# Transposes of the inner values in the arms of the next up product, rotating banks for the modulation vectors, last norms one tile later

## The chip, the core and the metric

One core of a Trainium2 chip runs the whole kernel in one launch. The metric is the device time of that launch in microseconds (us). The kernel before took 1029.82 us (median of three runs, 1028.65 to 1041.63).

The names of engines are those of the profile: PE (TensorE: products and transposes, from SBUF into PSUM), PEld (its weight loads), DVE (VectorE), ACT (ScalarE), POOL (GpSimd) and SP (SyncE, which here only issues transfers). Each engine has a sequencer that reads its instructions in order, works out the branches, loops and register values itself, and hands the others on to the engine. PSUM has eight banks of 128 x 512 words of float32.

## The reference

The reference is one step of a two-layer network for 128 context tokens and 256 latent tokens, in float32. The 384 rows are three tiles of 128. A layer does this:

```
shift1, scale1, gate1, shift2, scale2, gate2 = modulation(silu(cond) @ w_mod + b_mod)
h = LN(x) * (1 + scale1) + shift1
u = h @ w_in                           # 1024 x 3072; neighbourhood attention, short convolution,
                                       # differential attention from its columns
x = LN(ALPHA * x + gate1 * (concat(A, B, C) @ w_out)) * ln1_g + ln1_b
h = LN(x) * (1 + scale2) + shift2
scores = sigmoid(h @ w_router)         # 16 experts; best group of 4, top 2 inside it
hid = silu(h @ w1[e]) * (h @ w3[e])    # "up": 1024 x 256, twice, for the tokens of expert e
y = sum over the token's two experts of gate * (hid @ w2[e])   # "down": 256 x 1024
x = LN(ALPHA * x + gate2 * y) * ln2_g + ln2_b
```

The modulation vectors differ for context and latents. Outputs are x of both groups and the context's new keys and values.

## The kernel before, in words

**Order of work.** Each engine has its own program, written by hand, with a loop over the two layers. Engines meet at semaphores: an instruction waits until a counter has reached a value. In a layer come the projections (lines L467, L515, L518), 24 attention steps, the output projection (L603), the first norm and the router, the table of experts, the expert blocks, and the last norms.

**Banks.** `psum_plan` gives every product of the projections and the attention a slot: A, B, C (two banks each, the scores), D (transposed probabilities, the modulation vectors, transposed head outputs `mixT`) and E (head outputs). `claim` makes PE wait until the slot's last user has been read; `read_out` says that one has been. An attention step i on PE is: the scores of step i+2, the transposes of the probabilities of step i, the values of step i-1. After the values of steps 2, 5, 8 and 11, `mod_vector` (L481, 32 matmuls with the weights moving) makes one more vector; `pe.drain()` ends it (L474), and DVE adds the bias (`mod_out`, L1186 and L1188). In three cases of four the transposes `mixT` of an earlier head follow directly.

**Expert blocks.** The tokens that chose an expert are packed into blocks of 128 slots, or of 64 where no more are left (a half block). Weights of four experts lie in a ring of four buffers, which SP fills (L409 up, L412 down). How many blocks each expert has is known only on the chip, so PE reads a code per expert into a register and branches on it. `rest` is the loop over the blocks of one expert, and block i in it is, on PE:

1. `tokens_T`: transposes of the next block's tokens (L634), copied out by ACT (L1061);
2. the down product of the block before (L686 full, L697 half), copied and stored by ACT (L1098, L1103);
3. the transposes of the block's inner values, `hidden_T_full` (two, L673) or `hidden_T_half` (one, L678), which wait for DVE's last operation on them (L1591), and which ACT copies (L1082);
4. where the expert has another block, its up product (L656 full, L665 half). Otherwise the loop ends, and `places` of the next expert branches, waits for that expert's weights and calls its up product through `up_first` and `up_block`.

The inner values come from the up product by ACT (exponential, L1071) and four operations of DVE (L1584, L1586, L1588, L1591). While these run, PE does steps 1 and 2. POOL gathers the tokens two blocks ahead.

**Last norms.** For each tile t, DVE joins the two experts' rows (`combine`: L1603, L1604, L1337, L1161, L1167, L1168). POOL then takes the root (L1651), and DVE's `gain_bias` applies it (L1345 waits only for the mean and variance, L1350 for the root). In the first layer `pre_stats` follows (L1173, L1177), inside an `If` for each tile. In the last layer ACT stores x when the tile is done (L1148).

## Time and profile before

| | us |
|---|---|
| runs | 1028.65, 1029.82, 1041.63 (median 1029.82) |
| the profiled execution's own time | 1021.09 |
| its span | 1019.2 |
| PE busy in the span | 809.7 (79%) |
| DVE, ACT, POOL busy | 355.4, 213.8, 105.8 |
| expert blocks, layer 0 and 1 | about 354 to 504 and 836 to 978 |
| attention steps, layer 0 and 1 | about 175 to 254 and 675 to 751 |
| last norms, layer 0 and 1 | 514 to 545 and 988 to 1015 |

A row of the timeline says when an instruction (or a run of equal ones) began, how long it took, and in brackets how long its engine had been idle before it and what ended that. "issue" means that nothing the profile shows ended it: the sequencer had not handed the instruction over yet. Branches and register operations have no rows, so the time they take shows only as such idle time.

### The profile page before, as it was taken

What the parts mean: (1) busy time and instruction counts of PE and PEld (TensorE: products, weight loads), DVE (VectorE), ACT (ScalarE), POOL (GpSimd) and SP (SyncE); (2) the same over time, 40 slices, a digit from 0 to 9 for tenths busy, and PEclk for the clock granted to TensorE, in tenths of its full rate; (3) what the DMA queues carried; (4) which work ended last, traced back from release to release, by engine and by line L of the source; (5) the groups of instructions that cost most, each with busy time, mean ns of one, the idle gap of its engine ahead of it and who ended that gap; (6) DMA issues with size and microseconds to landing.
All of it is one profiled execution on the core that took longest, in us unless ns stands there. A gap on an engine that the chain in (4) does not pass through costs nothing.

```text
span 1019.2 us, 14213 instructions
## 1 busy us (share of the span) xinstructions
PE 809.7 (79%) x4124; PEld 527.4 (52%) x4125; DVE 355.4 (35%) x808; ACT 213.8 (21%) x513; POOL 105.8 (10%) x157
## 2 busy tenths in 40 slices
PE   3799999888995788989409999987899667899820
PEld 2675555554874644545208655555478654445400
DVE  1101203545475521212174011235527672122227
ACT  0320011445001122212124001044420102222210
POOL 0310000000010101102034000001000101001021
PEclk9899999979996899999759999999999678999965
DMA  9962297485244799798184422228520459973241
GB/s 378 381 251 83 83 377 283 181 326 207 83 166 164 304 415 425 272 424 285 47 329 194 161 87 98 83 98 331 208 83 1 145 191 414 421 319 123 82 144 63
DMA packets 39510, 221.89 MB, mean 218 GB/s; under 512 B 4976, under 2 KB 5808, under 8 KB 22544
## 3 DMA queue, kind: packets, MB, share of 16 engines
q1 hardware_dynamic: 19008, 155.50, 38.8%
q0 software_dynamic: 11952, 49.17, 13.2%
q10 hardware_dynamic: 8480, 16.33, 4.4%
q8 instruction: 39, 0.64, 0.3%
q14 instruction: 31, 0.25, 0.1%
HBM read 193.65 MB, written 27.33 MB: 217 GB/s over the span
## 4 chain that ended last, share of the span: by engine, by line
PE 61%; issue 10%; DVE 10%; PEld 6%; DMA 5%; ACT 2%; PEldq 2%; POOL 2%; ACTq 1%; SPq 0%; DVEq 0%; POOLq 0%
PE psum L518 18%; PE psum L656 7%; PE psum L515 7%; PE psum L665 6%; PE psum L603 4%; PE psum L686 3%; PEld psum L603 3%; DMA big<-in_weights 3%; PE psum L697 3%; PE psum L467 2%; PE psum L634 2%; PE psum L623 2%; PE psum L481 2%; PE psum L647 1%; POOL shared L1757 1%
## 5 line engine op out<-in xcount | busy, mean ns | idle before, releaser
L518 PE MATMUL psum<-big 128*128 128x384 f32 x576 | 191.1, 488 | 2.1 <-issue 2.1
L518 PEld LDWEIGHTS psum<-big 128*128 128x128 f32 x576 | 108.6, 190 | 76.0 <-issue 6.5
L665 PE MATMUL psum<-big,shared 128*64 128x256 f32 x576 | 70.8, 401 | 20.9 <-issue 18.5
L603 PE MATMUL psum<-big 128*128 128x256 f32 x384 | 83.9, 380 | 2.0 <-ACT big L1000 1.8
L1584 DVE TENSOR_SCALAR shared<-shared 128x128 f32<-128x128 f32 (+1 forms) x28 | 7.0, 251 | 208.3 <-ACT shared L1071 208.3
L603 PEld LDWEIGHTS psum<-big 128*128 128x128 f32 x384 | 72.8, 190 | 12.8 <-issue 3.2
L656 PE MATMUL psum<-big,shared 128*128 128x512 f32 x160 | 71.1, 597 | 8.5 <-issue 8.5
L515 PE MATMUL psum<-big 128*128 128x256 f32 x288 | 69.8, 404 | 8.2 <-DMA big<-in_weights 4.5
L467 PE MATMUL psum<-const,big 128*128 128x128 f32 x160 | 31.3, 308 | 47.2 <-ACT big L885 27.8
L665 PEld LDWEIGHTS psum<-big,shared 128*64 128x64 f32 x576 | 47.0, 145 | 41.2 <-issue 26.1
L481 PE MATMUL psum<-big,condT 128*32 128x256 f32 x768 | 51.5, 405 | 20.7 <-DMA big<-in_weights 15.9
L515 PEld LDWEIGHTS psum<-big 128*128 128x128 f32 x288 | 57.8, 204 | 18.8 <-issue 6.9
L467 PEld LDWEIGHTS psum<-const,big 128*128 128x128 f32 x160 | 19.6, 162 | 71.3 <-issue 61.3
L1254 DVE TENSOR_TENSOR wide<-psum,const 128x256 f32<-128x256 f32 x16 | 6.8, 424 | 133.8 <-PE psum L530 133.8
L656 PEld LDWEIGHTS psum<-big,shared 128*128 128x128 f32 x160 | 29.6, 190 | 43.8 <-issue 43.8
L481 PEld LDWEIGHTS psum<-big,condT 128*32 128x32 f32 x768 | 31.4, 117 | 37.7 <-issue 26.5
L697 PE MATMUL psum<-big,shared 128*64 128x512 f32 x144 | 40.6, 691 | 6.4 <-ACT shared L1082 5.7
L969 ACT ACTIVATE big<-psum,mxs 128x384 f32<-128x384 f32 (+1 forms) x72 | 36.0, 506 | 9.3 <-issue 6.0
L913 ACT ACTIVATE shared<-psum 128x384 f32<-128x384 f32 x24 | 11.8, 490 | 121.6 <-PE psum L518 63.0
L686 PE MATMUL psum<-big,shared 128*128 128x512 f32 x80 | 36.0, 593 | 0.0
L1586 DVE RECIPROCAL shared<-shared 128x128 f32<-128x128 f32 (+1 forms) x28 | 34.7, 1239 | 1.0
L1061 ACT ACTIVATE shared<-psum 128x1024 f32<-128x1024 f32 x28 | 28.7, 1024 | 25.4 <-PE psum L634 25.3
(242 smaller groups left out, 937.4 us busy)
## 6 DMA issues: line engine op xcount, KB each, us to landing
big<-in_weights SPq DMA_DIRECT2D x80, 1024.0 KB, 7.0
big<-in_experts SPq DMA_DIRECT2D x22, 2048.0 KB, 15.8
big<-in_experts SPq DMA_DIRECT2D x22, 1024.0 KB, 12.0
moe_rows<-ln_b POOLq DMA_DIRECT2D x3, 3584.0 KB, 26.6
moe_rows<-shared ACTq DMA_DIRECT2D x20, 256.0 KB, 5.1
moe_rows<-shared ACTq DMA_DIRECT2D x36, 128.0 KB, 7.5
ln_b<-in_ln POOLq DMA_DIRECT2D x4, 1024.0 KB, 6.4
gate_b<-mod_rows POOLq DMA_DIRECT2D x4, 1024.0 KB, 6.8
```

Of the source, the lines that this page charges most:

```text
L467: ins = pe.transpose(out[:, k * P:(k + 1) * P], src(k), ident)
L481: ins = pe.matmul(out[32 * g:32 * g + 32, :], condT[:, k, :], w[n][:, k, :], start=(k == 0), stop=(k == KC - 1), skip_group_check=True)
L515: ins = pe.matmul(bank(name)[:, 0:256], hT[:, k, part * P:(part + 1) * P], w[piece][:, k, :], start=(k == 0), stop=(k == KC - 1))
L518: ins = pe.matmul(bank(name)[:, 0:T], w[piece][:, k, part * P:(part + 1) * P], hT[:, k, :], start=(k == 0), stop=(k == KC - 1))
L603: ins = pe.matmul(y[:, 256 * n:256 * n + 256], mix[:, k, t * P:(t + 1) * P], w[:, k, :], start=(k == 0), stop=(k == KC - 1), skip_group_ch ...
L656: ins = pe.matmul(psD, xT[:, k * P:(k + 1) * P], w[:, 2 * DE * k:2 * DE * k + 2 * DE], start=(k == 0), stop=(k == KC - 1))
L665: ins = pe.matmul(psD[HALF * j:HALF * j + HALF, 0:DE], xT[:, k * P:k * P + HALF], w[:, 2 * DE * k + DE * j:2 * DE * k + DE * j + DE], star ...
L686: ins = pe.matmul(psC[:, 512 * n:512 * n + 512], hidT[:, k * P:(k + 1) * P], w[:, UP + D * k + 512 * n:UP + D * k + 512 * n + 512], start= ...
L697: ins = pe.matmul(psC[HALF * n:HALF * n + HALF, 0:512], hidT[:, HALF * k:HALF * k + HALF], w[:, UP + D * k + 512 * n:UP + D * k + 512 * n ...
L969: ins = act.activation(probs[:, i % 3, m, 0:nk], src, ACT.Exp, bias=mxs[:, i % 3, m:m + 1], accum_out=rsum[:, i % 3, m:m + 1])
L1061: act.activation(xT, psA, copy).then_inc(xT_ready, 1)
L1586: dve.reciprocal(gate, gate).then_inc(silu_step, 1)
```

## The change

**PE, expert blocks.** `hidden_T` always makes two transposes, also for a half block, where the second one's result is not read. It has moved out of `rest` into `up_next`, which takes the place of `up_first` and `up_block`: the branches are worked out first, and in the chosen arm stand the transposes, then the wait for the next expert's weights, then the up product. For the last block it stands ahead of the last down product.

**Banks.** The modulation vectors leave D and take their turn in A, B, C between the scores.

**DVE, last norms.** One `If` now encloses all three tiles. Its first arm holds what the first layer did before; in the last layer's arm tile t's `gain_bias` comes after tile t+1's `combine`.

```diff
@@ psum_plan
-    mixes = 0
+    mixes, scored = 0, 2
     for i, (kind, h, t) in enumerate(STEPS):
         if i + 2 < N_STEPS:
-            jobs.append((("score", i + 2), "ABC"[(i + 2) % 3]))
+            jobs.append((("score", i + 2), "ABC"[scored % 3]))
+            scored += 1
         jobs.append((("probT", i), "D"))
...
             if last == "da" and u == 2:
-                jobs.append((("mod", 2 + g), "D"))
+                jobs.append((("mod", 2 + g), "ABC"[scored % 3]))
+                scored += 1
@@ block.tensor
-            def hidden_T_full(i):
+            def hidden_T(i):
                 pe.wait_ge(hid_ready, i + 1)
                 for k in range(2):
                     ins = pe.transpose(psB[:, k * P:(k + 1) * P], hid[:, k * P:(k + 1) * P], ident)
                 ins.then_inc(hidT_full, 1)
-
-            def hidden_T_half(i):
-                pe.wait_ge(hid_ready, i + 1)
-                pe.transpose(psB[:, 0:P], hid[:, 0:P], ident).then_inc(hidT_full, 1)
...
-            def up_first(L, turn, q, i, left):
-
-                pe.wait_ge(up_in[q % BUFS], (L * (E // BUFS) + turn + q // BUFS) * 16 + 16)
-                up_block(L, q % BUFS, i, left)
-
-            def up_block(L, q, i, left):
+            def up_next(L, q, i, left, weights):
+
                 with pe.If(left > 0):
+                    hidden_T(i - 1)
+                    if weights is not None:
+                        pe.wait_ge(up_in[q], weights)
                     up_full_block(L, i, expert_buffer(q))
                 with pe.Else():
+                    hidden_T(i - 1)
+                    if weights is not None:
+                        pe.wait_ge(up_in[q], weights)
                     up_half_block(L, i, expert_buffer(q))
                 stop_here(pe, "pe")
@@ rest
-                    with pe.If(full_blocks - j > 0):
-                        hidden_T_full(i)
-                    with pe.Else():
-                        hidden_T_half(i)
                     with pe.If(blocks - j > 1):
-                        up_block(L, q, i + 1, full_blocks - j - 1)
+                        up_next(L, q, i + 1, full_blocks - j - 1, None)
@@ places
                 with pe.If(code // 4 % 4 > 0):
-                    up_first(L, turn, q, code // 256, code // 16 % 4)
+                    up_next(L, q % BUFS, code // 256, code // 16 % 4,
+                            (L * (E // BUFS) + turn + q // BUFS) * 16 + 16)
...
                 with pe.Else():
+                    hidden_T(code // 256 - 1)
                     down_before(L, turn, q, code)
@@ block.vector, last norms
-                for t in range(TILES):
-                    combine(t)
-                    gain_bias(t, 9 + t)
-                    with dve.If(L < DEPTH - 1):
+                stop_here(dve, "dve")
+                with dve.If(L < DEPTH - 1):
+                    for t in range(TILES):
+                        combine(t)
+                        gain_bias(t, 9 + t)
                         pre_stats(t, L + 1)
+                    stop_here(dve, "dve")
+                with dve.Else():
+                    restart()
+                    combine(0)
+                    for t in range(1, TILES):
+                        combine(t)
+                        gain_bias(t - 1, 8 + t)
+                    gain_bias(TILES - 1, 8 + TILES)
```

PE between a block's down product and the next up product, same expert, before (the first branch chooses the form of the transposes, L673 for a full block and L678 for a half one; L749 asks for another block, L727 chooses the form of the up product L656):

```order
L745 COMPARE_AND_BRANCH
L673 MATMUL psum<-const,shared 128x128 [waits hid_ready]
L673 MATMUL psum<-const,shared 128x128
L745 UNCONDITIONAL_BRANCH
L678 MATMUL psum<-const,shared 128x128 [waits hid_ready]
L747 UNCONDITIONAL_BRANCH
L749 ISA
L749 COMPARE_AND_BRANCH
L727 REGISTER_ALU
L727 COMPARE_AND_BRANCH
L653 REGISTER_ALU
L656 MATMUL psum<-big,shared 128x512 [waits hid_ready,xT_ready]
```

The same place now (L745 asks for another block, L721 chooses the arm, L675 are the transposes, L658 the up product):

```order
L745 COMPARE_AND_BRANCH
L721 ISA
L721 COMPARE_AND_BRANCH
L675 MATMUL psum<-const,shared 128x128 [waits hid_ready]
L675 MATMUL psum<-const,shared 128x128
L655 REGISTER_ALU
L658 MATMUL psum<-big,shared 128x512 [waits hid_ready,xT_ready]
```

Three branches stood ahead of the up product, two of them behind the transposes' wait; two stand there now, both ahead of the wait.

PE where the expert has no more blocks, before, from the loop's end (behind the transposes) to the next expert's up product:

```order
L736 REGISTER_ALU
L736 COMPARE_AND_BRANCH
L755 ISA
L755 COMPARE_AND_BRANCH
L723 ISA
L727 ISA [waits up_in1]
L727 COMPARE_AND_BRANCH
L653 ISA
L656 MATMUL psum<-big,shared 128x512 [waits hid_ready,xT_ready]
```

And now:

```order
L736 REGISTER_ALU
L736 COMPARE_AND_BRANCH
L751 ISA
L751 COMPARE_AND_BRANCH
L721 ISA
L721 COMPARE_AND_BRANCH
L673 REGISTER_ALU
L675 MATMUL psum<-const,shared 128x128 [waits hid_ready]
L675 MATMUL psum<-const,shared 128x128
L724 ISA
L655 ISA [waits up_in1]
L658 MATMUL psum<-big,shared 128x512 [waits hid_ready,xT_ready]
```

All three branches that stood between the transposes and the up product now stand ahead of the transposes, and the wait for the weights stands behind the last branch instead of ahead of it.

DVE, from the first tile's `gain_bias` to the second tile's `combine`, before:

```order
L1344 REGISTER_ALU
L1345 SCALAR_TENSOR_TENSOR x<-x,mv,ln_b 128x1024 [waits stats_ready]
L1350 SCALAR_TENSOR_TENSOR x<-x,lnv,ln_b 128x1024 [waits rstd_ready,dve_done]
L1624 COMPARE_AND_BRANCH [waits dve_done]
L1173 BN_STATS stats<-x 128x6 x2
L1175 ISA
L1177 BN_AGGR mv<-stats 128x2 [waits pre_half]
L1624 UNCONDITIONAL_BRANCH
L1601 REGISTER_ALU
L1603 SCALAR_TENSOR_TENSOR shared<-shared,gates 128x1024 [waits pick_in3,first_gated]
```

The last layer's arm now, from the second tile's `combine` to the first tile's `gain_bias`:

```order
L1603 REGISTER_ALU
L1605 SCALAR_TENSOR_TENSOR shared<-shared,gates 128x1024 [waits pick_in3,first_gated]
L1606 TENSOR_TENSOR shared<-shared,gate_b 128x1024 [waits dve_done]
L1339 SCALAR_TENSOR_TENSOR x<-x,shared 128x1024 [waits dve_done]
L1163 BN_STATS stats<-x 128x6 [waits dve_done] x2
L1169 BN_AGGR mv<-stats 128x2 [waits dve_done]
L1170 TENSOR_SCALAR lnv<-mv 128x1 [waits dve_done]
L1346 REGISTER_ALU
L1347 SCALAR_TENSOR_TENSOR x<-x,mv,ln_b 128x1024 [waits stats_ready]
L1352 SCALAR_TENSOR_TENSOR x<-x,lnv,ln_b 128x1024 [waits rstd_ready,dve_done]
```

The branch is gone from between two tiles, and the six operations of the next tile's `combine` stand between a tile's statistics and the operation that needs POOL's root.

## Rows read from the trace of the kernel before

**Rows 1.** The page: the span.
```profile
span 1019.2 us, 14213 instructions
```
**Rows 2.** Waits of PE, 340 to 510: total us, times, longest.
```profile
PE psum L665 <- issue: 9.0, 6, 2.5
PE psum L656 <- issue: 6.0, 5, 1.7
```
**Rows 3.** Waits of PE, 835 to 980.
```profile
PE psum L665 <- issue: 9.5, 5, 4.6
...
PE psum L656 <- issue: 2.5, 3, 1.1
```
**Rows 4.** Timeline, 388 to 394: start, us, operation, [idle before].
```profile
390.71 0.29 DVE L1591 TENSOR_TENSOR shared<-shared,psum 128x128 f32<-128x128 f32 x1
391.14 0.33 PE L678 MATMUL psum<-const,shared 128*128 128x128 f32 x1
...
393.06 1.52 PE L656 MATMUL psum<-big,shared 128*128 128x512 f32 x3 [1.60 <-issue]
```
**Rows 5.** Timeline, 404 to 434.
```profile
404.68 7.11 PE L656 MATMUL psum<-big,shared 128*128 128x512 f32 x16 [0.57 <-issue]
...
414.80 0.42 DVE L1591 TENSOR_TENSOR shared<-shared,psum 128x256 f32<-128x256 f32 x1
...
417.52 3.67 PE L665 MATMUL psum<-big,shared 128*64 128x256 f32 x32 [1.21 <-issue]
...
423.11 0.29 DVE L1591 TENSOR_TENSOR shared<-shared,psum 128x128 f32<-128x128 f32 x1
...
425.76 3.67 PE L665 MATMUL psum<-big,shared 128*64 128x256 f32 x32
```
**Rows 6.** Timeline, 870 to 876.
```profile
872.89 1.94 PE L697 MATMUL psum<-big,shared 128*64 128x512 f32 x8 [0.63 <-issue]
...
875.87 0.67 PE L656 MATMUL psum<-big,shared 128*128 128x512 f32 x1 [0.78 <-issue]
```
**Rows 7.** Chain that ended last, 340 to 430: start, us, what.
```profile
344.40 8.73 DMA big<-in_experts
353.13 1.00 issue
```
**Rows 8.** Timeline, 351 to 356: the second expert's up product, layer 0.
```profile
354.13 2.40 PE L665 MATMUL psum<-big,shared 128*64 128x256 f32 x10 [2.52 <-issue]
```
**Rows 9.** Timeline, 843 to 850: the same in layer 1.
```profile
848.79 1.55 PE L665 MATMUL psum<-big,shared 128*64 128x256 f32 x6 [4.63 <-issue]
```
**Rows 10.** Line L678, the half blocks' transpose: ns min/median/max.
```profile
L678 PE MATMUL psum<-const,shared x18: 272/330/333, 351.3 to 970.4; 128*128 128x128 f32 x18
```
**Rows 11.** Timeline, 402 to 404.5: a full block's two transposes.
```profile
403.67 0.44 PE L673 MATMUL psum<-const,shared 128*128 128x128 f32 x2 [0.75 <-DVE shared L1591]
```
**Rows 12.** Timeline, 201.9 to 205.5: after a modulation vector, mixT following.
```profile
201.99 0.42 DVE L1188 TENSOR_TENSOR mrow<-psum,mrow 128x256 f32<-128x256 f32 x1 [3.26 <-PEq L474]
...
202.53 0.55 PE L467 MATMUL psum<-const,head 128*128 128x128 f32 x3 [0.70 <-DVEq L1189]
...
204.06 0.58 ACT L969 ACTIVATE big<-psum,mxs 128x384 f32<-128x384 f32 x1
...
204.36 0.92 PE L544 MATMUL psum<-shared 64*128 64x384 f32 x4
```
**Rows 13.** Timeline, 190.95 to 192: after the first vector, no mixT.
```profile
191.22 0.49 PE L544 MATMUL psum<-shared 64*128 64x128 f32 x4 [0.33 <-issue]
```
**Rows 14.** Timeline, 993 to 1000: the last norms.
```profile
995.92 1.28 DVE L1350 SCALAR_TENSOR_TENSOR x<-x,lnv,ln_b 128x1024 f32<-128x1024 f32 x1 [0.54 <-POOL lnv L1651]
...
997.71 1.28 DVE L1603 SCALAR_TENSOR_TENSOR shared<-shared,gates 128x1024 f32<-128x1024 f32 x1 [0.50 <-DVE x L1350]
```
**Rows 15.** Timeline, 500 to 545: layer 0, after the first tile's norm.
```profile
522.87 1.29 DVE L1173 BATCH_NORM_STATS2 stats<-x 128x6 f32<-128x512 f32 x2 [0.23 <-DVE x L1350]
```
**Rows 16.** Transfers of the page, q: KB each, median us to landing.
```profile
out_y_sample<-x ACTq DMA_DIRECT2D x2, 512.0 KB, 2.6
```

More of the change, by code:

```diff
@@ L358, in hybrid_step_kernel @@
         psD_a, psD_g = (psD.rearrange("p (j v f) -> p j v f", j=2, v=2)[:, :, v, :] for v in range(2))
-        passed = {e: sem(f"passed_{e}") for e in ("sp", "pe", "act", "pool")}
+        passed = {e: sem(f"passed_{e}") for e in ("sp", "pe", "act", "pool", "dve")}
         def stop_here(eng, name):
@@ L865, in _ @@
                 await_read(pe, L, "index")
-                up_block(L, 0, first, (rows_of_lead - 1) // HALF)
+                with pe.If((rows_of_lead - 1) // HALF > 0):
+                    up_full_block(L, first, expert_buffer(0))
+                with pe.Else():
+                    up_half_block(L, first, expert_buffer(0))
+                stop_here(pe, "pe")
                 pe.wait_ge(table_ready, L + 1)
```

## The prediction

> **What bounds the kernel now.** I read the page first, then busy time by stage, PE's waits inside the two stages of expert blocks, the chain of waits, and then the timeline at the places where the changed instructions stand. The span is 1019.2 us [rows 1]. In the expert blocks PE is the busy engine and the chain of waits runs through it, so what is to be read there is what leaves PE idle. The answer is the word "issue": 9.0 us before half up products and 6.0 before full ones in layer 0 [rows 2], 9.5 and 2.5 in layer 1 [rows 3]. Nobody is waited for; the sequencer has not yet handed over the product.
>
> The timeline shows why. DVE's last operation on the inner values ends at 391.00, PE makes the transpose at 391.14, and the up product starts only at 393.06 [rows 4]: 2.06 us after the values were there, 1.60 of them idle. The next block of the same expert needs fewer branches, and there the idle time is 0.57 us (the product at 404.68) [rows 5]. At 417.52 the values were ready 2.30 us before, and PE had idled 1.21 [rows 5]. At 425.76 the interval is 2.36 us as well, yet there is no idle time, because a full down product was still running [rows 5]. So the distance from "values ready" to "next expert's up product" is 2.0 to 2.3 us of sequencer work whatever PE does meanwhile: the sequencer stood at the transposes' wait, and all branches came after it. That also says that it ran ahead of PE, past the down product, by the time the values came.
>
> In the attention stage and the last norms the places are small: PE waits 0.70 us for DVE's read of the modulation vector before `mixT` [rows 12], and DVE waits 0.54 us for POOL's root and 0.50 us in the branch between two tiles [rows 14].
>
> **The change, part by part.**
>
> *Branches ahead of the transposes' wait.* The idle times to be won, without the second expert's product, which waits for its weights: in layer 0 9.0 less 2.5, and 6.0, together 12.5 us at 10 places [rows 2, 8]; in layer 1 9.5 less 4.6, and 2.5, together 7.4 us at 7 places [rows 3, 9]. That is 19.9 us at 17 places, 1.17 each. At the other boundaries PE has no idle time and nothing is won. Where the sequencer has finished the branches when the values arrive, all of the 1.17 goes: transposes and up product are then handed over together. Whether it has depends on how far ahead it is. Seven places follow a full block, by my count in the timeline; there PE works 7 us on the up product and the sequencer has had all the time: 8.2 us, taken whole. Ten follow a half block. The one place where the sequencer was seen late is 872.89: the down product was handed over 0.63 us after PE was free, and the next up product came at 875.87, 2.98 us after it [rows 6]. If the sequencer were as late as that everywhere, only about a third of the other 11.7 us would be won (3.9); if it is as early as at 425.76, all. I take two thirds, 7.8, since at nearly every place the down product starts with no idle time before it, unlike at 872.89. So 16.0 us, between 12.1 and 19.9.
>
> *Second transpose.* One takes 0.33 us [rows 10], two take 0.44 [rows 11]; 18 half blocks pay 0.11 each: 2.0 us more. Nothing hides it where the up product waits for PE alone.
>
> *Wait for the weights behind the branch.* In layer 0 the second expert's weights end at 353.13, and 1.00 us passes before the product [rows 7, 8]. One comparison and one register operation stood there; now they come before the wait. I take 1.0 us. In layer 1 the trace names no releaser for the 4.63 us [rows 9], so the same saving lies between 0 and 1.0, and I take 0. The other experts' weights come well before they are needed, so the shorter stage meets no transfer at first.
>
> Expert blocks together: 16.0 - 2.0 + 1.0 = 15.0 us, with ends at 10.1 and 19.9 (both the second experts).
>
> A rule of the Trainium skill speaks against a part of this. By the rows the branches take 2.0 to 2.3 us between values and product at a new expert, and inside an expert 1.01 us between the transposes' start at 403.67 and the product at 404.68 [rows 4, 5, 11]. The Trainium skill's page "Advanced Engine Details and Errata", section "Control Flow Timing", gives about 51 ns for a jump and 108 ns for a comparison with branch; three comparisons and two jumps would then be an estimated 0.43 us per place, and 17 places could win only an estimated 7 us. The sum goes by the rows, which hold nothing but such instructions in those 2 us.
>
> *Modulation vectors in A, B, C.* D is then free while DVE adds the bias, and `mixT` follows at once. It waited 0.70 us [rows 12]. Where no `mixT` follows, PE still idles 0.33 us behind the vector [rows 13]; that is the drain, which stays. So 0.37 us for each of 3 vectors in 2 layers: 2.2 us, since DVE's next row maximum waits for the score behind `mixT`. Ends: 0 (DVE's chain absorbs it) and 4.2 (all of 0.70). At the first vector of a layer the transposes are queued behind a score, and nothing is won. The new waits: with a vector in the ring, some scores must wait for the exponentials of the step just before instead of the one before that. Behind the vector whose bias DVE adds at 201.99, ACT ends such exponentials at 204.64, and the score stands at 204.36 [rows 12]: 0.3 us late on PE. Behind it in PE's queue are transposes that wait for DVE's probabilities, themselves made from those exponentials, so I cost it at nothing.
>
> *Last norms.* In the last layer the 0.54 us for the root lies under the next `combine`, and the branch between tiles, 0.50 us, goes twice: 1.5 us [rows 14]. The second tile's store now starts one `gain_bias` before the last one; a store lands in 2.6 us [rows 16], and the two operations of the last `gain_bias` take about as long, so the last store is alone again. In layer 0 the branch before the first tile's statistics goes, 0.23 us [rows 15], on the path to the next layer's first transposes; the other tiles are behind projections. Together 1.7 us, ends 1.0 and 2.0.
>
> **Sum.** 15.0 + 2.2 + 1.7 = 18.9 us less. The profiled execution took 1021.09 us in all, 8.7 less than the median of the runs shown (1029.82); I know no reason for that and carry the ratio over: 1002.2 / 1021.09 = 0.981, so 1011 us.
>
> **The rivals.**
>
> *All of it is won.* The sequencer is always ahead: 19.9 in the blocks, 2.2 to 3 and 1.7 elsewhere, some 24 us, so 1006 us. For: the interval of 2.36 us without any idle time at 425.76 [rows 5]. Against: 872.89 [rows 6].
>
> *Most of the idle time stays.* Either the sequencer is late at the half blocks, or the idle time is not the branches' but comes with the hand-over of a product itself. With 0.4 us won at each of 17 places, 6.8, less 2.0 for the second transposes and with 1.0 for the weights, the blocks give 5.8; with 3.9 elsewhere 9.7 us, so 1020 us. The steady 2.0 to 2.3 us speak against it, as the distance is half as long inside an expert [rows 4, 5]. The Trainium skill's figures ("Advanced Engine Details and Errata", "Control Flow Timing") would point here.
>
> *The score banks cost.* If the 0.3 us of a score that waits for fresher exponentials does reach DVE, at 8 steps of each layer, 4.8 us are given back: 14 us, 1016 us.
>
> *Slower: the transposes lose their cover.* Before, they ran while the sequencer branched; now they stand in line behind the branches. If the sequencer reaches the arm later than the values by more than the old idle time (1.17 us in the mean), the up product comes no sooner, and its start moves back by the transposes: 17 x 0.44 = 7.5 us more, less 3.9 elsewhere: 3.6 us more, 1033 us. It decides where the sequencer comes to the down product together with PE, as at 872.89. Against it is the steady 2.0 to 2.3 us from the values, which a late sequencer would not give.
>
> *It does nothing:* excluded for the blocks by the order of the instructions, where the branches do stand ahead of the wait.
>
> **How the numbers follow.** The forecast has 0.52; all of it won 0.25; most of it staying 0.11; banks 0.08; slower 0.04. Two per cent, about what a measurement can tell from no change, is 20.6 us here. It is passed by the second case and the upper end of the first: faster 0.28, within 0.70, slower by over 2% 0.02, as the slower case reaches that only with something unforeseen. The range: from 24 to 25 us less (all upper ends) with a little for the spread of the runs, 1004, up to the late sequencer with small gains elsewhere, 1023.
>
> **What would show it.** In the changed profile PE's "issue" idle time before the up products should fall from 12.5 and 7.4 us to a few tenths each place or nothing, with the transposes and the product back to back. In its place there may be a wait of the transposes ("issue" before L675) where the sequencer is late: its sum is what the third left out of the forecast is about. The half block's transposes should read 0.44 us. `mixT` after a vector should follow within 0.4 us. DVE in the last layer should have no wait for POOL before the second operation of `gain_bias`. What would make the prediction wrong: new "issue" time of 1 us or more ahead of the transposes; ACT, which copies and stores between products, becoming the last one at half blocks, which would show as the inner values' exponential starting later after the up product's end.

## The result and the profile after

The changed kernel took 1000.03 us (median of 4 runs, 987.68 to 1019.31) against 1035.72 for the kernel before on the same chip (4 runs, 1028.65 to 1045.07): a ratio of 0.960 with an interval of 0.948 to 0.973. In a second set of runs the same program took 1006.84 us (6 runs) against 1029.51 (23 runs), a ratio of 0.988, 0.981 to 0.995. The ratios here and in the table compare only those runs of each kernel that were not slowed, so they are not the ratios of the medians. Both intervals lie below 1, so the change is faster; that it is faster by 2% is shown by the first set alone. How much it gains is the harder question, since single runs of either kernel lie up to 33 us apart.

The profiled execution took 1019.31 us, at a granted clock of 0.883 against 0.910 before. Its page hides the gain, so it is read stage by stage. The page:

```profile
span 1017.4 us, 14135 instructions
...
PEclk9999999976897789999659999999769757999965
```

The difference in clock lies in the attention. PE in 235 to 262 us (us, busy, granted clock, DMA share, GB/s), the kernel before:

```profile
235.00:262.00 27.00, 23.80 (x125) 1.00 0.58 229
```

The change:

```profile
235.00:262.00 27.00, 24.82 (x79) 0.56 0.27 109
```

At 1.00 (2.4 GHz) PE issued 125 products there, at 0.56, mostly 1.2 GHz, 79. From the transposes of the last `mixT` to the output projection the attention took 26.2 us instead of 16.4, in layer 0 and again in layer 1. It isn't the change's: in the second profile of the same program, which took 993.94 us, that stretch has the full clock:

```profile
235.00:262.00 27.00, 24.66 (x126) 1.00 0.42 173
```

**The expert blocks.** Waits of PE after, 340 to 510, then 835 to 980 (total us, times, longest), to be laid beside [rows 2, 3]:

```profile
PE psum L636 <- issue: 3.7, 2, 2.3
PE psum L667 <- issue: 2.9, 1, 2.9
PE psum L695 <- ACT shared L1084: 2.7, 1, 2.7
PE psum L675 <- DVE shared L1593: 2.7, 4, 0.8
PE psum L675 <- issue: 1.6, 1, 1.6
```

```profile
PE psum L667 <- issue: 3.4, 1, 3.4
PE psum L636 <- issue: 3.3, 3, 2.2
...
PE psum L675 <- issue: 1.9, 1, 1.9
```

Before, products of L665 and L656 waited 15.0 us on "issue" at 11 places in layer 0. Now one product of L667 does, the second expert's, and L658 has no row at all. In its place 1.6 and 1.9 us of "issue" stand ahead of one pair of transposes (L675) in each layer; those are the second expert's too. The timeline at an expert's boundary, DVE's end of the inner values first, then PE; it answers to [rows 4]:

```profile
396.18 0.29 DVE L1593 TENSOR_TENSOR shared<-shared,psum 128x128 f32<-128x128 f32 x1
```

```profile
394.85 1.94 PE L695 MATMUL psum<-big,shared 128*64 128x512 f32 x8
396.72 0.44 PE L675 MATMUL psum<-const,shared 128*128 128x128 f32 x2
397.07 5.39 PE L658 MATMUL psum<-big,shared 128*128 128x512 f32 x12
```

The values are there at 396.47 and the product starts at 397.07: 0.60 us where it was 2.06, and no idle time. The second expert is the exception:

```profile
358.44 0.43 PE L675 MATMUL psum<-const,shared 128*128 128x128 f32 x2 [1.56 <-issue]
361.79 2.83 PE L667 MATMUL psum<-big,shared 128*64 128x256 f32 x12 [2.92 <-issue]
```

From the first expert's up product (350.69) to this one 11.10 us pass; before it was 9.75 [rows 8]. From here to the end of the layer's last up product the change needs 121.6 us (to 483.43) and the kernel before 134.5 (to 488.63). In layer 1 the same two figures are 106.8 against 114.8, and the second expert's product comes 12.89 us after the first's, where it was 11.42 in the kernel before. The granted clock is 0.98 in all four of these stretches, so the gain in them is not clock. PE's idle time in them fell from 15.2 to 2.7 us and from 8.7 to 2.0.

**Modulation vector and `mixT`**, which answers to [rows 12]:

```profile
200.22 0.54 PE L469 MATMUL psum<-const,head 128*128 128x128 f32 x3 [0.42 <-issue]
...
202.54 0.92 PE L546 MATMUL psum<-shared 64*128 64x384 f32 x4 [0.43 <-ACT big L971]
```

**Last norms.** Operations of `gain_bias`, and the first one of the last `combine`, which answer to [rows 14]:

```profile
1001.58 1.28 DVE L1352 SCALAR_TENSOR_TENSOR x<-x,lnv,ln_b 128x1024 f32<-128x1024 f32 x1
1003.17 1.29 DVE L1605 SCALAR_TENSOR_TENSOR shared<-shared,gates 128x1024 f32<-128x1024 f32 x1 [0.31 <-DVE x L1352]
...
1011.65 1.28 DVE L1347 SCALAR_TENSOR_TENSOR x<-x,mv,ln_b 128x1024 f32<-128x1024 f32 x1 [0.24 <-DVE x L1352]
1012.97 1.28 DVE L1352 SCALAR_TENSOR_TENSOR x<-x,lnv,ln_b 128x1024 f32<-128x1024 f32 x1
```

No wait for POOL is left. From the first `combine` to DVE's last operation 25.36 us, 26.56 before.

### The profile page after: what moved, and what is told of

It reads as the page before. It is cut to its first block, busy times and chain, and to the rows that moved or that the text cites. A ratio compares the mean times of both kernels' runs of the same rounds, so it can differ in the third digit from the quotient of the medians.

```text
span 1017.4 us, 14135 instructions
## 1 busy us (share of the span) xinstructions
PE 833.5 (82%) x4142; PEld 535.4 (53%) x4143; DVE 355.2 (35%) x808; ACT 213.9 (21%) x513; POOL 108.9 (11%) x157
## 3 DMA queue, kind: packets, MB, share of 16 engines
q0 software_dynamic: 11952, 49.17, 13.1%
## 4 chain that ended last, share of the span: by engine, by line
PE 65%; DVE 11%; issue 8%; PEld 5%; DMA 4%; ACT 2%; PEldq 2%; ACTq 1%; POOL 1%; DVEq 0%; SPq 0%; POOLq 0%
PE psum L520 18%; PE psum L658 7%; PE psum L517 7%; PE psum L667 6%; PE psum L483 4%; PE psum L605 4%; PE psum L684 3%; PEld psum L605 3%; DMA big<-in_weights 3%; PE psum L469 3%; PE psum L695 3%; PE psum L636 2%; PE psum L625 2%; PEldq L591 1%; PE psum L649 1%
## 5 line engine op out<-in xcount | busy, mean ns | idle before, releaser
L667 PE MATMUL psum<-big,shared 128*64 128x256 f32 x576 | 72.1, 407 | 8.6 <-issue 6.3
L469 PE MATMUL psum<-const,big 128*128 128x128 f32 x160 | 36.8, 350 | 44.4 <-ACT big L887 28.1
L658 PE MATMUL psum<-big,shared 128*128 128x512 f32 x160 | 70.5, 594 | 0.0
L483 PE MATMUL psum<-big,condT 128*32 128x256 f32 x768 | 54.0, 420 | 20.0 <-DMA big<-in_weights 15.8
L469 PEld LDWEIGHTS psum<-const,big 128*128 128x128 f32 x160 | 22.4, 181 | 73.7 <-issue 68.4
L667 PEld LDWEIGHTS psum<-big,shared 128*64 128x64 f32 x576 | 42.4, 147 | 33.2 <-issue 14.2
L658 PEld LDWEIGHTS psum<-big,shared 128*128 128x128 f32 x160 | 29.6, 190 | 33.9 <-issue 33.7
```

Of the source, the lines that this page charges most:

```text
L469: ins = pe.transpose(out[:, k * P:(k + 1) * P], src(k), ident)
L483: ins = pe.matmul(out[32 * g:32 * g + 32, :], condT[:, k, :], w[n][:, k, :], start=(k == 0), stop=(k == KC - 1), skip_group_check=True)
L658: ins = pe.matmul(psD, xT[:, k * P:(k + 1) * P], w[:, 2 * DE * k:2 * DE * k + 2 * DE], start=(k == 0), stop=(k == KC - 1))
L667: ins = pe.matmul(psD[HALF * j:HALF * j + HALF, 0:DE], xT[:, k * P:k * P + HALF], w[:, 2 * DE * k + DE * j:2 * DE * k + DE * j + DE], star ...
```

## The experiments

Every run lists its time and its granted clock, and in every kernel the two go together. A fit through 206 runs (left out: one of banks at 2849 us and one of before at 1104 us, which I can't explain), with a level for each kernel and one slope for all, has a slope of 8.6 us for each 0.01 of clock and leaves 1.4 us of scatter. So beside the ratios I give the **level at a clock of 0.90**, whose uncertainty is 0.9 to 1.7 us. It has one weakness. The clock is not only something that happens to a kernel: in a stall of 12.5 us in after_pad8 (below) the granted clock was 0.60, and in the 4.2 us behind it 0.57. So for the three rows with 74 packets the level takes off a part of what the stalls cost, and the differences of the medians (50 to 52 us) are the better figure. Kernels of one set ran on one chip.

| kernel | median us (runs) | ratio to before | level at 0.90 | packets |
|---|---|---|---|---|
| before | 1029.6 (85) | | 1028.9 | 39 |
| the change | 1006.5 (12) | 0.960, then 0.988 | 1003.8 (-25.1) | 39 |
| blocks | 1081.5 (6) | 1.059 (1.051 to 1.067) | 1057.5 (+28.6) | 74 |
| banks | 1028.0 (12) | 1.000 (0.994 to 1.006) | 1025.8 (-3.1) | 39 |
| norms | 1030.9 (12) | 1.000 (0.993 to 1.008) | 1026.9 (-2.0) | 39 |
| blocks_pad224 | 1035.5 (12) | 1.002 (0.996 to 1.007) | 1031.9 (+3.0) | 40 |
| after_pad128 | 999.7 (3) | 0.981 (0.971 to 0.990) | 1011.6 (-17.3) | 41 |
| before_pad128 | 1032.6 (9) | 1.013 (1.008 to 1.017) | 1032.4 (+3.5) | 41 |
| after_ahead | 1001.7 (4) | 0.981 (0.973 to 0.990) | 1008.2 (-20.7) | 39 |
| blocks_pad64 | 1009.8 (6) | 0.982 (0.972 to 0.991) | 1012.8 (-16.0) | 41 |
| after_pad24 | 1015.6 (10) | 0.989 (0.981 to 0.996) | 1011.6 (-17.3) | 41 |
| before_two | 1026.1 (12) | 0.998 (0.993 to 1.004) | 1026.9 (-1.9) | 39 |
| blocks_again | 1079.4 (3) | 1.036 (1.019 to 1.053) | 1057.1 (+28.2) | 74 |
| blocks_pad8 | 1010.3 (3) | 0.977 (0.966 to 0.987) | 1011.7 (-17.2) | 41 |
| after_pad64 | 995.9 (3) | 0.960 (0.948 to 0.972) | 1005.6 (-23.3) | 41 |
| after_pad8 | 1057.1 (3) | 1.022 (1.009 to 1.034) | 1044.9 (+16.1) | 74 |
| before_pad8 | 1029.6 (9) | 1.006 (1.000 to 1.013) | 1028.2 (-0.7) | 39 |
| after_ahead_pad8 | 1007.5 (3) | 0.979 (0.962 to 0.995) | 1005.3 (-23.6) | 39 |

"Packets" are those of queue q8 in one profile. It carries TensorE's instructions: with 128 more of them (before_pad128) it has 41 packets for 39 and the other instruction queue, q14, stays at 31, and when only DVE's program grows (norms) q8 stays at 39 and q14 has 33. The columns are packets, MB, share of 16 engines. The change:

```profile
q8 instruction: 39, 0.64, 0.2%
```

The kernel blocks (blocks_again and after_pad8 have the same row):

```profile
q8 instruction: 74, 1.21, 0.5%
```

1.21 MB in 74 packets is 16 KB each. The theories: A, the trace's prices hold; B, the part on the blocks is worth all of the difference; C, the rotation keeps the clock up; D, the place of TensorE's program decides; E, the parts act on each other.

**First set: the three parts apart.** *blocks* has only the hunks on `hidden_T`, `up_next`, `rest`, `places` and the first up product (now written out in place, since `up_block` is gone), *banks* only the first hunk, *norms* only the last; *all* is the whole change once more.

> Only the expert blocks' part (transposes in the arms of the next up product). Theory A (the trace's own prices; the rest of the 4% is TensorE's granted clock, which in the attention stages of different runs of one and the same program is now 1.2, now 2.4 GHz): the time from the first up product to the end of the last one falls by 11.5 us in layer 0 and 6.5 in layer 1, 18 us in all, ratio about 0.98; single runs of this kernel still spread over some 25 us. Theory B (this part is worth the whole 36 to 41 us): ratio 0.96.

> Only the modulation vectors in the score banks. Theory A: attention stages shorter by 0.8 us each at the same clock, ratio 0.998 give or take the spread. Theory C (the rotation is what lets the attention stages keep 2.4 GHz): the stages stay at a clock of 0.9 or more in most runs, and the ratio is 0.98 or less.

> Only the last norms one tile later. All theories: 1.5 to 2 us less after the last down product, ratio 0.998; nothing elsewhere but the spread of the clock.

> The changed kernel once more, beside its parts. Theory A: its runs fall on a few levels some 10 to 12 us apart according to how many attention stages ran at the low clock (about 990, 1005, 1019), and before has the same levels some 22 us higher; runs of the two with like clocks differ by 20 to 24 us. Theory B or C: they differ by 36 to 41 us also at like clocks.

Measured: theory A for three of the four. banks and norms give 3.1 and 2.0 us at equal clock, which fits their terms, though neither is told from no change by its ratio, and the rotation doesn't keep the clock up: the mean clock was 0.901 for banks, 0.898 for the change and 0.900 before. The runs of *all* fall on 994, 1006 to 1008 and 1018 us and stand 25 us under before at equal clock, near A's 20 to 24 and far from 36 to 41. But blocks alone fits no theory: it was **52 us slower** than before. Its PE, 340 to 530:

```profile
PE psum L634 <- issue: 38.9, 4, 14.5
PE psum L673 <- issue: 7.8, 3, 3.8
```

L634 is `tokens_T`, the first work of a block; in the change it had 3.7 us. The part on the blocks takes away the idle time before up products here too (L665 and L656 have no row), and a greater one stands ahead of other work. Between 330 and 500 us 22 packets of instructions came, 8 in the change.

**Second set: move the program and nothing else.** One edit, with N = 224, 128, 64, 24 or 8 for the number in a kernel's name:

```
+            for _ in range(N):
+                stop_here(pe, "pe")
             for s in SLOT_BANK:
                 pe.sem_inc(free[s], 1)
```

> The part on the expert blocks alone, as in the run that took 1081.5 us, with 224 semaphore increments put in front of TensorE's first wait. They run once, while TensorE waits for its first weights, and only move the rest of its program. Theory D (place of the program): the trace of the 1081.5 us run fetched 74 packets of 16 KB of TensorE's instructions, every other kernel so far 39, and 22 of them between 330 and 500 us (8 in the whole change), so the turn loop there spans one packet too many; the shift gives 39 packets again, no idle of 10 to 14 us named issue, and a time 15 to 23 us under the kernel before (1006 to 1014 where before has 1029), since this part shortens the two stretches of expert blocks by 11.5 and 6.5 us in the trace of the whole change. Rival E (the parts act on each other): the part is slow for want of the rotated score banks, the shift changes nothing, 74 packets or a like number and 1075 to 1085 us.

> The whole change with 128 semaphore increments in front of TensorE's first wait; nothing else differs. Theory D: half a packet of shift puts its turn loop over the same number of packets as in the slow kernel, so 65 to 80 packets of instructions instead of 39, idle named issue of some 10 us before products of the expert blocks, and 40 to 75 us more than the whole change, so 1045 to 1080. Rival E: the place doesn't matter and the time is that of the whole change, some 1006 us, with 39 packets.

> The kernel before with the same 128 increments. Theory D: its turn loop is some 50 instructions shorter than that of the change and fits wherever it begins in the first third or so of a packet; moved by half a packet it doesn't, so over 60 packets and 1060 to 1095 us. Under D weaker (only the longer loop can fail): 39 packets and 1029. Rival E: 39 packets and 1029.

The 74 packets fell to 40, and 46 us of the 52 went: theory D for blocks, against E. Its own price disturbs the rest of the figure: PE's first product came at 37.19 us instead of 13.30. after_pad128 and before_pad128 stayed at 41 packets: my idea of how the loop lies over packets (a period of one packet, half of it bad) was wrong. PE's first product comes 8.7 to 8.9 us later in them, so up to 8 us of their levels may be that start and not the place.

In *after_ahead* the transposes stand once, ahead of the branch on the next block's size:

```
+                hidden_T(i - 1)
                 with pe.If(left > 0):
-                    hidden_T(i - 1)
```

> The whole change with the transposes of the inner values put back in front of the branch on the next block's size, still two of them in every case. Only what the arms were for is undone. Theory A (idle named issue before the up products is sequencer work behind the values' wait): the 2.0 us between values and product come back in part, since one branch of two stands behind the wait; of the 25 us at equal granted clock between the kernels, 5 to 12 are given back, so 1011 to 1018 us. Rival F (the gain comes from elsewhere: the one branch less on the transposes' own size, the fused order): under 3 us given back, 1004 to 1009. 39 packets of instructions in both.

4.4 us are given back at equal clock, between the two theories. With 8 increments in front (below) it is 1.5. So the branch between transposes and product costs little. Where the transposes stand behind a running down product the distance is unchanged: at 381.39 the transposes and at 381.70 the product, 0.31 us apart as in the change. Where the transposes had waited for DVE the branch shows: 0.82 us at 372.53, against 0.37 ahead of a half block's product in the change (953.13 to 953.50):

```profile
372.53 0.44 PE L675 MATMUL psum<-const,shared 128*128 128x128 f32 x2 [0.75 <-DVE shared L1592]
...
381.39 0.38 PE L675 MATMUL psum<-const,shared 128*128 128x128 f32 x2
381.70 3.67 PE L667 MATMUL psum<-big,shared 128*64 128x256 f32 x32
```

**Third set.** *before_two* is the kernel before with `hidden_T_full` always, without the branch on the transposes' own size:

```
-                    with pe.If(full_blocks - j > 0):
-                        hidden_T_full(i)
-                    with pe.Else():
-                        hidden_T_half(i)
+                    hidden_T_full(i)
```

> The kernel before without the branch on the transposes' own size: both transposes always, where they stood, behind the down product and ahead of the loop's end and of the branches to the next up product. Theory A (the sequencer's path from the values' wait through the loop's end and the branches to the next product costs 2.0 us, and the moved transposes save it): that path is as before, the idle named issue before up products stays at 15 us in the first layer, and the second transpose costs some 2 us, so 1029 to 1032, ratio 1.00. Rival G (the branch on the own size is most of it): the idle falls by half or more, 1013 to 1021 us, ratio 0.985 to 0.99.

Theory A. PE's waits, 340 to 510:

```profile
PE psum L665 <- issue: 7.9, 6, 2.6
PE psum L656 <- issue: 5.2, 5, 1.5
```

13.1 us instead of 15.0, and the level 1.9 us lower: that branch is 1.9 us of the gain, net of the second transpose. With after_ahead this brackets the rest: what the move saves is, by elimination, the way from the last block's transposes out of its loop, into the next place and to its table code. All of that stood behind the wait and now stands before it.

> The part on the expert blocks alone, moved by 64 increments instead of 224. The 224 took 23.8 us off the start (TensorE's first product at 37.19 us instead of 13.30), so 0.155 us each beyond what the wait for the first weights hides; 64 of them take 9.9 us and should lie inside that wait. Theory D: any shift that takes the turn loop off the one bad place restores 39 to 41 packets of instructions, and the part's own worth shows: the expert blocks took 149.9 and 132.7 us in the run with 224, against 157.7 and 139.7 in the kernel before, so 15 us less than before, 1014 where before has 1029, ratio 0.985. Rival E (without the rotated banks the part is worth nothing): 1029, ratio 1.00. Rival H (only a large shift cures it): 74 packets and 1075 to 1085 us.

> The whole change with 24 increments in front. Its turn loop is word for word that of the part on the expert blocks alone, and stood 24 instructions earlier only because the rotated banks take 24 instructions on TensorE's queue out of the attention; with 24 more it begins exactly where it began in the kernel that took 1081.5 us. Theory D (place alone decides): some 74 packets, idle of 10 to 14 us named issue, expert blocks of about 189 and 157 us, 1050 to 1065 us. Rival E (the rotation itself protects): 39 packets, 1005 us. If the place has to be met together with the branch history or the traffic of that run: something between, 45 to 60 packets.

blocks_pad64 is what blocks alone is worth: 16.0 us (blocks_pad8: 17.2), its first product at 13.43. The 64 increments still put the second vector at 22.27 us (20.96 in blocks_pad8), but by 44.4 us the two are level to 0.2 us, so next to nothing is lost at the start. after_pad24 was to reproduce the slow place and did not (41 packets), though its position inside the program was that of blocks by my count. It cost 8 us all the same, as more idle time at the same two products:

```profile
PE psum L636 <- issue: 8.1, 3, 4.4
PE psum L675 <- issue: 4.7, 1, 4.7
```

**Fourth and fifth set: is it the program, and whose?**

> The part on the expert blocks alone once more, nothing changed, built and loaded anew. If its 52 us more are a property of the program (theory D): 74 packets of instructions again, stalls of 10 to 14 us ahead of the same products, 1075 to 1090 us. If they were a chance of one load of the program: 39 to 41 packets and 1010 to 1014 us, as with 64 increments in front.

> The same part moved by 8 increments. Theory D with a narrow bad place: 39 to 41 packets, 1010 to 1020 us. With a broad one: 60 to 80 packets, 1060 to 1085 us. If blocks_again is quick as well, this says nothing on the place.

> The whole change moved by 64 increments. At equal granted clock it stood 25 us under the kernel before at its own place, and 17 under it with 24 and with 128 in front; its parts one by one came to 16.1 (blocks, at a shift of 64), 3.1 (banks) and 2.0 (norms), 21 together. If those 21 are what the change is worth and the rest is the place, a third place gives 17 to 25 under before, so 1004 to 1012 at a clock of 0.90, with 39 to 41 packets.

> The whole change moved by 8 increments. If its own place is a broad good one: 25 us under before at equal granted clock, 1004 at 0.90. If every shift moves some packet boundary into a branch: 17 to 21 under before, 1008 to 1012 at 0.90. No run at 74 packets is expected.

The slow program is slow again in a new build (1079.42 us, 74 packets): a property of the program, not of a load. Eight increments cure it (1010.34 us). And the same eight in front of the **whole change**, which costs nothing at the start (first product 13.41), bring it to 74 packets and 1057 us. That is 50.6 us over the change's median and 41 over its level; the two stretches of expert blocks alone are 46.2 us longer (163.7 and 135.0 for 132.7 and 119.7). I had written that no run at 74 packets was expected. Its waits, 340 to 530, and one place of the timeline:

```profile
PE psum L636 <- issue: 33.1, 4, 12.5
PE psum L675 <- issue: 4.5, 1, 4.5
PE psum L667 <- issue: 2.5, 1, 2.5
```

```profile
461.84 1.97 PE L636 MATMUL psum<-const,v_sb 128*128 128x128 f32 x8 [12.53 <-issue]
463.74 2.74 PE L695 MATMUL psum<-big,shared 128*64 128x512 f32 x8
466.41 0.44 PE L675 MATMUL psum<-const,shared 128*128 128x128 f32 x2
466.69 3.60 PE L658 MATMUL psum<-big,shared 128*128 128x512 f32 x8
```

The queue of instructions of after_pad8 in 448 to 462 us, around that stall:

```profile
q8 instruction: 4, 0.07, 2.4%
```

A stall of 12 us comes about once in a turn of the loop over experts (390.91, 449.31, 501.49, the last 7 us); between them products follow each other as well as in the change. Packets of instructions in 400 to 480 us: 13, against 1 in the change. In the change 7 packets come in the first turn (335 to 403 us) and none in 403 to 497; in after_pad8 9 come in the one turn from 403 to 462. So the loop is fetched anew in each turn, and one packet starts 0.8 us before the stall of 449.31 and three inside it.

> The kernel before moved by the same 8 increments that took the whole change from 39 to 74 packets of instructions and from 1004 to 1045 us at a granted clock of 0.90. Its turn loop is 581 instructions of TensorE's queue, the change's 606 (a matmul counted once). Theory D with the loop's length (a shorter loop withstands the same shift): 39 to 41 packets and 1027 to 1033 us. If any program can be hit: 60 to 80 packets and 1060 to 1085 us.

> The whole change with its transposes in front of the branch instead of in both arms, moved by 8 increments; its turn loop is 586 instructions. Theory D with the loop's length: 39 to 41 packets and, at a granted clock of 0.90, 1004 to 1010 us, against 1045 for the whole change moved by 8; then the two copies of the transposes are what brings the loop over an edge. If the place alone counts: over 60 packets and 1040 or more.

Both stay at 39 packets. The same eight increments don't hit the kernel before, whose turn loop has 581 instructions on TensorE's queue, nor after_ahead with 586, but do hit the change with 606. That supports the loop's length, together with its place, as the condition; it isn't shown for other shifts. after_ahead is within 1.5 to 4.4 us of the change where the change has a good place, and was never seen in a bad one. No kernel here beats the change at its own place, and after_pad64 and after_ahead_pad8 are not told from it (1.8 and 1.5 us).

The page "Runtime: NRT & Kernel Launch" of the Trainium skill, section "Instruction fetch mechanics", says that instructions are refilled in blocks of 16 KiB and that a taken branch to a target outside the window held forces a fetch before execution goes on. The packets of 16 KB and the stalls once in each turn of the loop agree; that it is the branch back to the loop's start which sets a stall off was not separated. Of running on from one block into the next the section says that the cost is "mostly hidden"; for the branch it gives no price, and at the place of after_pad8 shown above it was 12.53 us.

## Why the prediction was wrong

Two steps failed. The first is the size of the term "branches ahead of the transposes' wait": 16.0 us were taken because a late sequencer was expected at the half blocks, and it was late at none of the places counted. The second is what had no term: the place of the program (up to 8 us between places at which the loop is held, 50 where it is not) and, in the range, the spread of the runs. What bounds the kernel was right.

The forecast was 1011 us (1004 to 1023); measured were 1000.03, and the likeliest outcome "within 2%" was right by the second set (0.988) and wrong by the first (0.960). The second set's median, 1006.84, lies inside the range: which side of 1004 a median of four runs falls on was in part luck. At the clock of 0.90 the change stands at 1003.8, where 1029.8 less 18.8 gave 1011. Of the 11 us, 6.3 are the difference's size (25.1 for 18.8), 0.9 the base (1029.8 for 1028.9), and 3.8 the four runs: their two middle ones had a clock of 0.897 and 0.909, which gives 1003.8 less 0.3 x 8.6, or 1001.2, and the last 1.2 are scatter.

- **What bounds the kernel: right.** The "issue" idle before up products was the sequencer's work behind the values' wait. It fell from 15.0 and 12.0 us to 2.9 and 3.4, and the distance from values to product at the place shown from 2.06 to 0.60 us. One row was misread on the way: the 2.36 us at 425.76 [rows 5] were not the sequencer's. A full down product ran until 425.72, and at three of the four places behind a full down product the change still has 2.1 to 2.5 us.
- **Branches ahead of the wait, -16.0: the mis-sized term.** I took two thirds of the 11.7 us after half blocks because of one late hand-over, 872.89 [rows 6]. All was won: no idle before L658, and before L667 at the second expert only. Behind the second expert the stages became 12.9 and 8.0 us shorter. These 20.9 are net of the second transpose, so they stand against a forecast of 14.0 and an upper end of 17.9; 19.2 of them are idle time of PE. It isn't clock, which is 0.98 in these stretches before and after. As for the late hand-over, a packet of instructions starts at 869.6, 3.3 us before it, as one starts 2.4 to 3.1 us before each product of the second expert in before and the change; so that row may have shown a fetch, and not how far ahead the sequencer runs. That wasn't tested.
- **Second transpose, 2.0 given back: right in size.** Where a down product ran up to the transposes, the up product started 0.20 us after the one transpose (425.56 to 425.76) and starts 0.31 after the two (389.85 to 390.16), 0.11 more, as forecast. Elsewhere, the second experts apart, the distance is now 0.22 to 0.41 us, and the loss is covered by what the branches gave.
- **Weights' wait behind the branch, 1.0 gained: not seen at the change's own place.** From the first to the second up product 11.10 and 12.89 us passed, 1.35 and 1.5 more than before. But that distance varies as much with no change in TensorE's program: 9.75 and 12.34 us in layer 0 of before and norms, 12.89 and 11.18 in layer 1 of the change and all. So neither a gain nor a loss is shown. The row that I read as weights and branches [rows 7] and the unexplained 4.63 us of layer 1 [rows 9] hold a fetch: one packet of instructions starts in each of these gaps, at 351.0 and 846.1, and in the change at 359.3 and 854.9. Which branch sets it off wasn't separated. In after_pad64 and after_pad128 L667 has no "issue" row at all; there 9.05 and 8.76 us pass in layer 0, and the product waits for the transfer, as the term had assumed. In after_pad64:

```profile
350.40 4.03 PE L667 MATMUL psum<-big,shared 128*64 128x256 f32 x19 [0.72 <-DMA big<-in_experts]
```

- **Blocks together, -15.0.** From the first up product to the end of the last: 144.3 to 132.7 and 126.2 to 119.7, together 18.0, at a clock of 0.98 and 0.97 before and 0.97 and 0.96 after. At equal clock blocks_pad64 and blocks_pad8 have 16.0 and 17.2. So the stage term was short by 1 to 3 us.
- **Branch costs.** The measured 16 to 17 us of the blocks decide for the rows and against 7 us. What costs 2 us is the whole chain through loop end, place and table code; a single branch with its register work is 0.45 us by after_ahead at 372.53 (0.82 for 0.37), and less on average, since most of it is covered. The Trainium skill's "Advanced Engine Details and Errata", "Control Flow Timing", has 108 ns for a comparison with branch; the rest of the 0.45 would have to be the register work, which no run here separates.
- **Modulation vectors, -2.2: near.** The idle before `mixT` is 0.42 for 0.70; from the first score to the transposes of the last `mixT` (63.2 us before, 62.4 after, at a clock of 0.89 in both) the attention of layer 0 gained 0.8 us, where 1.1 were forecast for a layer, and banks alone has -3.1 for both. The wait behind the rival at 0.08 does occur, 0.43 us for ACT at 202.54, but it doesn't reach DVE: from `mixT` to the next transposes that wait for DVE 3.90 us pass, and 3.82 before.
- **Last norms, -1.7: near.** -1.20 of 1.5 at the end of the last layer, since 0.31 and 0.24 us still stand behind `gain_bias` where the 0.50 of the branch were to vanish, and 0.07 for each tile in layer 0 (0.23 to 0.16) where 0.23 was forecast; norms alone has -2.0.
- **Rivals.** "All of it is won", 1006 at 0.25, was the nearest one. The slower one didn't come: "issue" of 1 us or more ahead of the transposes, named as a sign of being wrong, is there at one place a layer (1.6 and 1.9 us) and no more. But another way to a slower kernel exists: it is the place of the program, with 50 us, and I had no rival for it.
- **Range.** "A little for the spread of the runs" was a term without a row. The profiled execution's 1021.09 stood 8.7 us under the median and was put aside with "I know no reason"; less the 24 us of the upper ends it gives 997, and a lower end there would have followed from the rows.

The parts one by one come to 16.0 + 3.1 + 2.0 = 21.1 us, my 18.9 nearly. The whole is 25.1 at its place, 23.3 with 64 instructions in front, 17.3 with 24. So about 4 of the 25 us aren't in the parts; moving the program alone takes up to 8 away, so the place is enough to explain them, but that the parts help each other isn't excluded.

## What to carry to other kernels

Put a wait as late as possible behind the branches: what the sequencer does while its engine is still busy was free here, and what it did behind the wait cost up to 2.3 us each time, so read the distance from "operand ready" to "next product" and not only the idle time. When a loop with branches grows, count the packets of instructions in the profile before and after: a change in one part can move another part's loop, and a part measured alone can be slow (1.059) for no reason of its own. Where the clock of single runs differs, compare at equal granted clock, unless the kernel has stalls of its own that lower it, and move the program by a few instructions before a difference under 2% is believed.

## What the runs showed that I had not expected

- Eight semaphore increments that run once, hidden under the wait for the first weights, make a kernel 50.6 us slower (the change to after_pad8, medians; 41 at equal clock) or 71 us faster (blocks to blocks_pad8, 1081.5 to 1010.3; 46 at equal clock).
- TensorE's instruction packets (39, 41 or 74) tell the three cases apart, though q8 has 0.5% of the DMA engines' time at most. In the expert blocks of all runs, a gap of TensorE named "issue" and with no packet beside it is 2.3 us at most (485.72 in the change), one with a single packet 6.1 at most, one with three or four 7 to 14.6.
- An increment costs 0.155 us of TensorE's queue: 96 more of them (224 less 128) moved the first product from 22.28 to 37.19.
- The granted clock of the attention differs from run to run of one program, with 10 us a layer between its two levels; a slope of 8.6 us for 0.01 of mean clock holds over all kernels.
- Open: what exactly makes a place bad, and why three or four packets, each under 2.5 us in transfer, hold TensorE for 12 us. after_pad24 should have met the place of blocks and didn't, and shifts of 8, 24, 64 and 128 of the same program gave 41, 8, 2 and 8 us more (the last with a later start), in no order that I can explain.
